# Feed-forward thirds of 6, 8 and 8 chunks, and the context's norm sum two chunks later in the first pair

## The chip, the core and the metric

The kernel runs on one core of a Trainium2 chip. The metric is device time in microseconds (us) from launch to end. TensorE (PE in the rows) multiplies matrices, VectorE (DVE) and ScalarE (ACT) work elementwise, GpSimd (POOL) adds squares, SyncE (SP) issues the weight transfers. PEld is TensorE's own loading of stationary operands.

## The reference, cut to what matters

Two layers over 512 latent tokens and 256 context tokens of width 1024. Each layer has a feed-forward block, a token mixer and a second feed-forward block, each behind a modulated RMS norm:

```python
def modulate(x, w, shift, scale):
    return rmsnorm(x, w) * (1 + scale) + shift
def swiglu(h, w_up, w_down):
    a, b = jnp.split(h @ w_up, 2, axis=-1)
    return (jax.nn.silu(a) * b) @ w_down          # hidden width 2816 = 22 x 128
x   = x   + 0.5 * g1  * swiglu(modulate(x,   nw[0], sh1, sc1), ffn1_up[l], ffn1_down[l])
ctx = ctx + 0.5 * cg1 * swiglu(modulate(ctx, nw[0], ch1, cs1), ffn1_up[l], ffn1_down[l])
# then the mixer (w_in, pooling and gated linear attention, gates, w_out) with its own norm,
# then the second feed-forward block; in the last layer ctx stops behind w_in
```

`modulation` (the shifts, scales and gates) is a matrix product of a single vector with a weight of 1024 x 9216 in each layer.

## The kernel before

Everything lies transposed: 128 channels on the partitions, the 768 tokens (512 latent, then 256 context) along a row. A width of 1024 is 8 chunks of 128 channels. Each float32 operand is held as two halves, a rounded one and the rest (`whi`, `wlo` of a weight, `hhi`, `hlo` of the normed input, `mhi`, `mlo` of the hidden layer), and each product is three matmuls: hi times hi, hi weight times lo input, lo weight times hi input.

**Phases.** `make_plan` lists the phases in order. A feed-forward block is cut into thirds of its 22 hidden chunks (`THIRDS`, line 59). Each third is an `up` phase (one pair of weight units, a and b, for each hidden chunk; a pair leaves one chunk of `mhi`, `mlo`) and a `down` phase (8 output chunks in 4 pairs of units, each unit summing over the third's chunks). The mixer is `proj`, `gates` and `out`. `fk` is the number of chunks that a down unit sums over. A unit of TensorE's work is `unit_products` (lines 1021 to 1038); its first one in a down phase waits chunk by chunk until the hidden layer is there (`m_ready`, line 1027).

**Jobs.** The modulation's product is done by VectorE beside the phases, one job for one pair: 16 multiply-adds (`mod_accumulate`, lines 1444 to 1460), then TensorE sums over the partitions (`mod_sums`, line 1099) at the end of the pair, in its queue. `make_plan` gives each phase as many jobs as it has pairs, less two in the very first phase, and none in the last down phase of a block.

**Joins.** Where a block ends and the next norm follows, the last four output units are done apart (`tail`, on TensorE lines 1187 to 1195): first all four for the latent tokens, then all four for the context, and between them TensorE sums the squares of the latent tokens (`norm_sum`, line 1077) and spreads their norm factors over the partitions (`norm_spread`, line 1091). Then follows the first pair of the next phase (`first_pair`, line 1040): its latent part, chunk k = 0 to 7, each waiting for its chunk of `hlo` (`h_ready`, line 1054), then its context part, likewise. Inside the latent part stand two steps for the context (`second_half`, lines 1148 to 1161): the sum of the context's squares and, later, the spread of its factors. There are five such joins: 1 after the first block of layer 0 (next phase `proj`), 2 after `out` of layer 0 (next `up`, with jobs), 3 after the second block of layer 0 (next `up`, with jobs), 4 after the first block of layer 1 (next `proj`), 5 after `out` of layer 1 (next `up`, latent tokens alone in two halves of 256, where the second half takes the place of the context).

**Order on the other engines.** ScalarE's queue in a join is written out in `tail` (lines 1299 to 1321): squares, the weights' rounding, the chunks of `hhi` (line 1341), and `root(ph["norm"] + 1, ...)` (line 1333), the root of the context's sum, after chunk 3 of `hhi` and ahead of chunk 4. VectorE's is in lines 1564 to 1596: `scaled` (line 1512, writes `htmp`) and `rest` (line 1522, writes `hlo`) by turns, the updates of x (line 1559), the reciprocal of the context's roots (line 1475) after chunk 4 of `hlo`, and a wait for the context's spread ahead of the first context chunk of `htmp`. Where the next phase is `proj`, a copy of the factors (line 1595) stands ahead of the last `hlo`.

Of the kernel before, what the change touches and what calls it, by code (L numbers as in the profile page):

```python
# [51 lines left out]
DC = D // P  # L52
# [3 lines left out]
MODC = N_MOD * DC  # L56
MODJ = MODC // 2
START_JOBS = 2 * DC // 2
THIRDS = ((0, 8), (8, 8), (16, 6))
SQ_ADDED = DC - 2  # L60
FIRST_BANKS = (4, 0, 1, 2)
POOL_REC = GRID_H + GRID_W
# [19 lines left out]
BOTH = ((0, SEQ), (SEQ, CTX))  # L82
# [4 lines left out]
def make_plan():  # L87
# [7 lines left out]
    def add(kind, layer, pairs, ffn=0, third=0, jobs=0, units=None, parts=BOTH, ahead=None):  # L95
        nonlocal unit, pair, job
        units = 2 * pairs if units is None else units
        plan.append(dict(kind=kind, layer=layer, ffn=ffn, third=third, unit=unit, pair=pair, parts=parts, ahead=ahead,
                         pairs=pairs, units=units, job=job if plan else job - 2, jobs=jobs))
        unit, pair, job = unit + units, pair + pairs, job + jobs  # L100

    def add_ffn(layer, ffn, jobs):
        end = layer == DEPTH - 1 and ffn == 1
        parts = LATENT if end else BOTH
        for t, (_, n) in enumerate(THIRDS):
            add("up", layer, n, ffn, t, jobs[2 * t], parts=parts)
            add("down", layer, DC // 2, ffn, t, jobs[2 * t + 1], parts=parts,
                ahead=BOTH if t == len(THIRDS) - 1 and not end else None)

    left = DEPTH * MODJ - START_JOBS  # L110
    slots = [n for _, k in THIRDS for n in (k, DC // 2)]
    for layer in range(DEPTH):
# [48 lines left out]
def build(nc, t):  # L161
# [294 lines left out]
    def jobs_before(ph):  # L456
        return min(ph["job"] + ph["jobs"], DEPTH * MODJ)

    def m_base(l, ffn, third=0):

        hidden = sum(n for _, n in THIRDS)
        return hidden * (2 * l + ffn) + DC * (l + ffn) + sum(n for _, n in THIRDS[:third])

# [4 lines left out]
    def h_base(a):  # L468


        return 2 * DC * a - DC * max(0, a - (4 * DEPTH - 2)) + DC * max(0, a - (4 * DEPTH - 1))
# [445 lines left out]
    with ctx:  # L917
# [4 lines left out]
        def _(sp):  # L922
# [32 lines left out]
            for ph in plan:  # L955
                l, kind, u0, j0 = ph["layer"], ph["kind"], ph["unit"], ph["job"]
                f0, fk = THIRDS[ph["third"]]
                up = t["ffn1_up" if ph["ffn"] == 0 else "ffn2_up"][l].rearrange("(c p) n -> p c n", p=P)
# [61 lines left out]
        def _(pe):  # L1020
# [61 lines left out]
            def norm_sum_ahead(ph, half):  # L1082
                norm_sum((ph["ahead"][half],), ph["used"] + SQ_ADDED + 2 * half, ph["sq"] + DC + half * DC // 2)

            def norm_spread(n, parts, jobs):

                pe.wait_ge(mod_done, jobs)
                pe.wait_ge(rec_ready, n + 1)
                for pt in parts:
                    for b in part_blocks(pt):  # L1090
                        mm = nc.tensor.transpose(bank(6, b * P, P), tok[:, b:b + 1].to_broadcast([P, P]), ident[:])
                mm.then_inc(bc_ready, 1)
# [55 lines left out]
            def second_half(n_ph):  # L1148


                def inside(n_pt, k):
                    before = plan[n_ph - 1]
                    if n_ph and before["ahead"]:
                        if (n_pt, k) == (0, 2):
                            norm_sum_ahead(before, 1)
                        if (n_pt, k) == (0, 4 if before["ahead"] is BOTH else DC - 1):
                            if before["ahead"] is LATENT_HALVES:
                                a = 4 * plan[n_ph]["layer"] + 3 * plan[n_ph]["ffn"]
                                pe.wait_ge(ht_ready, h_base(a) + DC)
                            norm_spread(before["norm"] + 1, before["ahead"][1:], jobs_before(before))  # L1160
                return inside
# [708 lines left out]
```

## Time and profile before

| what | value |
|---|---|
| median of 3 runs | 3251.37 us (3248.11 to 3253.08) |
| the profiled execution's own time | 3254.89 us |
| its span in the trace | 3253.1 us |
| TensorE busy | 3105.7 us, 95% of the span |
| VectorE, ScalarE, GpSimd busy | 1555.0, 836.4, 224.2 us |
| mean granted TensorE clock | 0.972 of full speed |

TensorE's share is near the whole span, so time is found where it stands idle or runs at the lower clock, and such places are looked up one by one in the timeline. A row of the timeline is one instruction or a run of alike ones; what stands in brackets is the engine's idle time ahead of it and who ended it.

### The profile page before, as it was taken

Reading aid. Unit: us, or ns where it says so; the run is one execution under the profiler, and the core shown is the slowest. Engines: PE = TensorE matmul, PEld = TensorE weight load, DVE = VectorE, ACT = ScalarE, POOL = GpSimd, SP = SyncE. Lnnn points to the kernel's source line nnn. Section 1 sums busy time; section 2 is a strip of 40 time slices with the busy share of each in tenths; the row PEclk is TensorE's granted clock in tenths of the full one; section 3 lists DMA queues with packets and bytes.
Section 4 is the critical chain, followed back from the end, with each engine's and each line's share of the span. In section 5 each row is a group of like instructions: output and inputs, shape, how many; then the busy total and the mean of one; then the engine's idle time right before and its main releaser. Section 6 shows DMA issues by size and latency. Waiting matters only on the chain.

```text
span 3253.1 us, 43346 instructions
## 1 busy us (share of the span) xinstructions
PE 3105.7 (95%) x16692; PEld 2625.9 (81%) x16692; DVE 1555.0 (48%) x2699; ACT 836.4 (26%) x1108; POOL 224.2 (7%) x213
## 2 busy tenths in 40 slices
PE   7999999999779999999999999999999779999998
PEld 4888888887568888888888888888887558888886
DVE  2565565544473336565555652222254464443333
ACT  3211111242332223112212311121234233332223
POOL 1000000107000010000000100000015000100001
PEclk9999999999789999999999999999999889999999
DMA  6334334221002214244442332212113103323331
GB/s 199 111 110 123 110 103 137 59 69 49 10 10 62 64 59 123 84 130 136 122 120 82 96 97 59 65 58 65 57 39 85 33 10 94 103 84 91 90 97 65
DMA packets 455603, 273.42 MB, mean 84 GB/s; under 512 B 9754, under 2 KB 453828, under 8 KB 455492
## 3 DMA queue, kind: packets, MB, share of 16 engines
q1 hardware_dynamic: 454404, 268.42, 28.8%
q10 hardware_dynamic: 1088, 3.47, 0.3%
q8 instruction: 75, 1.23, 0.2%
q14 instruction: 36, 0.29, 0.0%
HBM read 269.77 MB, written 2.10 MB: 84 GB/s over the span
## 4 chain that ended last, share of the span: by engine, by line
PE 89%; DVE 7%; ACT 2%; issue 1%; DMA 0%; POOL 0%; ACTq 0%; DVEq 0%; POOLq 0%
PE ps L1030 51%; PE ps L1036 26%; PE ps L1058 2%; PE ps L1178 2%; PE ps L1099 2%; DVE states L875 1%; PE ps L1183 1%; DVE hlo L1522 1%; PE ps L1138 1%; PE ps L598 1%; PE ps L569 1%; DVE htmp L1512 1%; PE ps L560 1%; PE ps L1077 1%; PE ps L523 1%
## 5 line engine op out<-in xcount | busy, mean ns | idle before, releaser
L1030 PE MATMUL ps<-hhi,whi 128*128 128x512 f32 (+1 forms) x3088 | 880.8, 353 | 0.9 <-ACT whi L1271 0.9
L1030 PE MATMUL ps<-hlo,whi 128*128 128x512 f32 (+1 forms) x3088 | 872.9, 350 | 0.0
L1441 DVE TENSOR_TENSOR wlo<-wraw,whi 128x1024 fp32r<-128x1024 f32 x371 | 461.2, 1245 | 663.3 <-ACT whi L1271 659.7
L1271 ACT ACTIVATE whi<-wraw 128x1024 fp32r<-128x1024 f32 x371 | 391.5, 1056 | 1033.7 <-PE ps L1036 999.5
L1036 PE MATMUL ps<-hhi,wlo 128*128 128x512 f32 (+1 forms) x3088 | 615.4, 350 | 6.2 <-DVE wlo L1441 6.2
L1036 PEld LDWEIGHTS ps<-hhi,wlo 128*128 128x128 f32 x3088 | 494.1, 189 | 90.7 <-DVE wlo L1441 6.9
L1030 PEld LDWEIGHTS ps<-hhi,whi 128*128 128x128 f32 x3088 | 495.5, 189 | 87.1 <-issue 2.2
L1030 PEld LDWEIGHTS ps<-hlo,whi 128*128 128x128 f32 x3088 | 495.1, 189 | 83.5 <-issue 0.5
L1456 DVE SCALAR_TENSOR_TENSOR macc<-modraw,cond,macc 128x256 f32<-128x256 f32 x896 | 365.4, 478 | 0.0
L1030 PE MATMUL ps<-mhi,whi 128*128 128x512 f32 (+1 forms) x1184 | 336.1, 351 | 2.6 <-DVE mlo L1657 1.5
L1030 PE MATMUL ps<-mlo,whi 128*128 128x512 f32 (+1 forms) x1184 | 334.2, 349 | 0.0
L1653 DVE TENSOR_TENSOR mtmp<-ps,stmp 128x512 f32<-128x512 f32 (+1 forms) x154 | 82.7, 573 | 384.6 <-ACT stmp L1392 384.6
L1036 PE MATMUL ps<-mhi,wlo 128*128 128x512 f32 (+1 forms) x1184 | 235.9, 349 | 0.0
L1030 PEld LDWEIGHTS ps<-mhi,whi 128*128 128x128 f32 x1184 | 188.8, 188 | 35.8 <-DVE mlo L1657 2.8
L1036 PEld LDWEIGHTS ps<-mhi,wlo 128*128 128x128 f32 x1184 | 188.9, 188 | 32.1
L1030 PEld LDWEIGHTS ps<-mlo,whi 128*128 128x128 f32 x1184 | 188.9, 188 | 31.9
L1392 ACT ACTIVATE stmp<-ps 128x512 f32<-128x512 f32 (+1 forms) x154 | 70.7, 504 | 557.7 <-PE ps L1036 557.6
L1667 DVE SCALAR_TENSOR_TENSOR x<-ps,gate,x 128x512 f32 (+3 forms) x156 | 89.9, 635 | 176.3 <-PE ps L1036 176.3
L1790 POOL MEMSET ssq<- 128x768 f32 x7 | 5.2, 743 | 2448.0 <-PE ps L1036 2050.7
L1657 DVE TENSOR_TENSOR mlo<-mtmp,mhi 128x768 f32 (+3 forms) x88 | 78.5, 892 | 93.3 <-ACT mhi L1396 93.3
L1396 ACT ACTIVATE mhi<-mtmp 128x768 f32 (+3 forms) x88 | 69.8, 793 | 108.4 <-DVE mtmp L1653 108.4
L1058 PE MATMUL ps<-hhi,whi 128*128 128x256 f32 (+1 forms) x240 | 87.1, 363 | 11.0 <-DVE hlo L1522 10.7
(181 smaller groups left out, 2593.7 us busy)
## 6 DMA issues: line engine op xcount, KB each, us to landing
wraw<-in_ffn_up SPq DMA_DIRECT2D x176, 512.0 KB, 3.9
modraw<-in_w_mod SPq DMA_DIRECT2D x66, 1024.0 KB, 5.2
wraw<-in_ffn_down SPq DMA_DIRECT2D x64, 512.0 KB, 3.7
wraw<-in_w_in SPq DMA_DIRECT2D x64, 512.0 KB, 4.0
wraw<-in_ffn_down SPq DMA_DIRECT2D x32, 384.0 KB, 3.1
wraw<-in_w_out SPq DMA_DIRECT2D x16, 512.0 KB, 3.7
first_mod<-in_w_mod SPq DMA_DIRECT2D x6, 1024.0 KB, 12.3
wraw<-in_w_br_pool SPq DMA_DIRECT2D x16, 256.0 KB, 2.7
```

Source lines behind the costliest of these rows:

```text
L1030: nc.tensor.matmul(o, whi[:, slot, k, :], a[:, k * NT + t0:k * NT + t0 + n], start=(k == 0 and a is hi), stop=False)
L1036: mm = nc.tensor.matmul(o, wlo[:, slot, k, :], hi[:, k * NT + t0:k * NT + t0 + n], start=False, stop=k == kk - 1)
L1058: mm = nc.tensor.matmul(o, w[:, (unit + s) % 2, k, :], a[:, k * NT + t0:k * NT + t0 + n], start=(k == 0 and w is whi and a is hhi and open ...
L1099: mm = nc.tensor.matmul(bank(6, 2 * c + h, 1), macc[:, buf, c, h * P:(h + 1) * P], ones[:, 0:1], start=True, stop=True)
L1271: nc.scalar.activation(whi[:, slot2], wraw[:, slot4], ACT.Copy).then_inc(hi_split, 1)
L1392: ins = nc.scalar.activation(stmp[:, h, pt[0]:pt[0] + pt[1]], pair_ps(buf, 0, pt), ACT.Silu)
L1396: nc.scalar.activation(mhi[:, ds((2 * i + h) * NT, c)], mtmp[:, h, 0:c], ACT.Copy).then_inc(mhi_done, 1)
L1441: nc.vector.tensor_tensor(wlo[:, slot2], wraw[:, slot4], whi[:, slot2].bitcast(F32), ALU.subtract).then_inc(lo_split, 1)
L1456: ins = nc.vector.scalar_tensor_tensor(out=macc[:, buf, c, :], in0=modraw[:, buf, k, :], scalar=cond[:, c * DC + k:c * DC + k + 1], in1=ma ...
L1653: ins = nc.vector.tensor_tensor(mtmp[:, h, pt[0]:pt[0] + pt[1]], pair_ps(buf, 1, pt), stmp[:, h, pt[0]:pt[0] + pt[1]], ALU.mult)
L1657: nc.vector.tensor_tensor(mlo[:, ds((2 * i + h) * NT, c)], mtmp[:, h, 0:c], mhi[:, ds((2 * i + h) * NT, c)].bitcast(F32), ALU.subtract).th ...
L1667: ins = nc.vector.scalar_tensor_tensor(out=x[:, ds(n * NT + t0, m)], in0=pair_ps(buf, s, (t0, m)), scalar=gate[:, ds(e * DC + n, 1)], in1= ...
```

## The change

The thirds become 6, 8 and 8 chunks, so that a block's last down phase, and with it the tail of joins 1, 3 and 4, sums over 8 chunks in place of 6, and the first over 6 in place of 8. In the first pair of all five joins the context's sum moves from ahead of chunk 2 to ahead of chunk 4. The context's spread moves from ahead of chunk 4 to ahead of chunk 6 at joins 1 to 4; at join 5 it stays ahead of chunk 7.

```diff
-THIRDS = ((0, 8), (8, 8), (16, 6))
+THIRDS = ((0, 6), (6, 8), (14, 8))
...
                     if n_ph and before["ahead"]:
-                        if (n_pt, k) == (0, 2):
+                        if (n_pt, k) == (0, 4):
                             norm_sum_ahead(before, 1)
-                        if (n_pt, k) == (0, 4 if before["ahead"] is BOTH else DC - 1):
+                        if (n_pt, k) == (0, 6 if before["ahead"] is BOTH else DC - 1):
```

TensorE's queue at join 2, in the first pair, as a piece of the difference; `ssq` is the running sum of squares, and a row with `h_ready` opens a chunk for one of the pair's two units:

```order
+L1058 MATMUL ps<-hhi,whi 128x512 [waits h_ready]
+L1058 MATMUL ps<-hlo,whi 128x512
+L1058 MATMUL ps<-hhi,wlo 128x512
 L1077 MATMUL ps<-ones,ssq 128x1 [waits sq_used]
 L1077 MATMUL ps<-ones,ssq 128x1
```

Twelve such added rows, chunks 2 and 3 for both units (the last three are shown), now stand ahead of the sum, and twelve less between the spread and the context part.

TensorE's queue at join 1, in the tail, one of the four context units (`whi_more` and `wlo_more` are the third and fourth weight slots):

```order
 L1178 MATMUL ps<-mlo,whi_more 128x256
-L1183 MATMUL ps<-mhi,wlo_more 128x256 x6
+L1178 MATMUL ps<-mhi,whi_more 128x256
+L1178 MATMUL ps<-mlo,whi_more 128x256
+L1178 MATMUL ps<-mhi,whi_more 128x256
+L1178 MATMUL ps<-mlo,whi_more 128x256
+L1183 MATMUL ps<-mhi,wlo_more 128x256 x8
```

Each unit of the tail grows from 18 to 24 matmuls.

ScalarE's queue at the same join in the changed kernel, from the square of an updated x (`sq`) over the root (`tok`) to the context's chunks of `hhi`:

```order
L1296 ACTIVATE sq<-x 128x256 [waits sq_used,ahead_x]
L1341 ACTIVATE hhi<-htmp,modv 128x512 [waits ht_ready]
L1296 ACTIVATE sq<-x 128x256 [waits sq_used,pair_free]
L1341 ACTIVATE hhi<-htmp,modv 128x512 [waits ht_ready]
L1333 ACTIVATE tok<-ps,eps 128x2 [waits var_ready]
L1341 ACTIVATE hhi<-htmp,modv 128x512 [waits ht_ready] x4
L1341 ACTIVATE hhi<-htmp,modv 128x256 [waits ht_ready] x8
```

These rows are the same before and now: nothing moved on ScalarE here, and the root, which waits for TensorE's sum (`var_ready`), stands ahead of the last four latent chunks of `hhi`.

## Rows read from the trace of the kernel before

**Rows 1.** The page: busy time by engine, and the chain that ended last.
```profile
PE 3105.7 (95%) x16692; PEld 2625.9 (81%) x16692; DVE 1555.0 (48%) x2699; ACT 836.4 (26%) x1108; POOL 224.2 (7%) x213
...
PE 89%; DVE 7%; ACT 2%; issue 1%; DMA 0%; POOL 0%; ACTq 0%; DVEq 0%; POOLq 0%
```
**Rows 2.** Waits of TensorE: line, releaser, us in total, times, longest.
```profile
PE ps L1058 <- DVE hlo L1522: 10.7, 6, 4.8
PE ps L1099 <- DVE macc L1456: 10.1, 2, 5.2
...
PE ps L1178 <- ACT whi L1284: 3.2, 4, 1.0
PE ps L1077 <- ACT sq L1296: 1.8, 3, 0.6
```
**Rows 3.** Timeline, join 2: start, us, engine, line, operation, count, idle before.
```profile
1231.80 0.40 PE L1058 MATMUL ps<-hhi,whi 128*128 128x512 f32 x1
...
1234.60 0.50 PE L1077 MATMUL ps<-ones,ssq 128*128 128x1 f32 x4
...
1236.04 0.26 ACT L1333 ACTIVATE tok<-ps,eps 128x2 f32<-128x2 f32 x1 [0.60 <-PE ps L1077]
1236.20 0.71 ACT L1341 ACTIVATE hhi<-htmp,modv 128x512 fp32r<-128x512 f32 x1
...
1236.94 0.75 DVE L1522 SCALAR_TENSOR_TENSOR hlo<-htmp,modv,hhi 128x512 fp32r<-128x512 f32 x1
...
1238.74 0.38 PE L1091 MATMUL ps<-ident,tok 128*128 128x128 f32 x2
...
1240.69 0.48 DVE L1512 SCALAR_TENSOR_TENSOR htmp<-x,amul,ps 128x256 f32<-128x256 f32 x1
...
1256.14 1.86 PE L1099 MATMUL ps<-ones,macc 128*128 128x1 f32 x8 [5.16 <-DVE macc L1456]
```
**Rows 4.** Timeline, join 3, which stands for joins 1 and 4 too.
```profile
1808.08 0.47 PE L1178 MATMUL ps<-mhi,whi 128*128 128x512 f32 x1 [0.74 <-ACT whi L1284]
...
1833.81 0.47 PE L1058 MATMUL ps<-hhi,whi 128*128 128x512 f32 x1
...
1838.25 0.61 PE L1077 MATMUL ps<-ones,sq 128*128 128x1 f32 x4 [0.62 <-ACT sq L1296]
...
1840.23 0.63 PE L1058 MATMUL ps<-hlo,whi 128*128 128x512 f32 x1
1840.66 0.63 PE L1058 MATMUL ps<-hhi,wlo 128*128 128x512 f32 x1
...
1844.04 0.48 DVE L1512 SCALAR_TENSOR_TENSOR htmp<-x,amul,ps 128x256 f32<-128x256 f32 x1
```
**Rows 5.** Timeline, the context's end at join 4, and join 5.
```profile
2435.95 0.19 PEld L1058 LDWEIGHTS ps<-hhi,whi 128*128 128x128 f32 x1 [0.20 <-DVE hlo L1522]
...
2861.37 0.38 PE L1091 MATMUL ps<-ident,tok 128*128 128x128 f32 x2
2861.79 0.48 DVE L1512 SCALAR_TENSOR_TENSOR htmp<-x,amul,ps 128x256 f32<-128x256 f32 x1 [1.29 <-PE ps L1091]
```
**Rows 6.** Stretches: length, busy (count) PE, PEld, DVE, ACT, POOL; granted clock; DMA.
```profile
1836.67:1838.70 2.03, 1.41 (x13) 1.31 (x12) 1.73 (x3) 0.92 (x2) 0.00 (x0) 1.00 1.09 371
1839.10:1842.50 3.40, 3.40 (x10) 2.62 (x9) 3.35 (x6) 2.03 (x4) 0.00 (x0) 0.50 1.19 292
1234.60:1235.86 1.26, 1.26 (x13) 1.26 (x12) 0.82 (x2) 0.84 (x2) 0.00 (x0) 1.00 1.09 387
1235.90:1239.30 3.40, 3.40 (x17) 2.76 (x18) 3.33 (x7) 2.33 (x4) 0.00 (x0) 1.00 1.16 309
2856.07:2857.30 1.23, 1.23 (x14) 1.23 (x13) 0.70 (x3) 0.66 (x2) 0.00 (x0) 1.00 0.00 0
2857.30:2860.70 3.40, 3.40 (x27) 3.12 (x27) 2.73 (x7) 2.08 (x5) 0.00 (x0) 1.00 0.02 5
```
**Rows 7.** Timeline, the first unit of a down phase that sums over 6 chunks, layer 1.
```profile
2364.24 0.62 PE L1030 MATMUL ps<-mhi,whi 128*128 128x512 f32 x2 [0.68 <-DVE mlo L1657]
```

## The prediction

> **What bounds the kernel now.** I read the page first. TensorE is busy 95% of the span and makes 89% of the chain that ended last [rows 1], so what moves the time is TensorE standing idle or running at its lower clock. The number of products does not change: 22 hidden chunks are cut otherwise. Next I read TensorE's waits [rows 2]. Four of them belong to the joins: for `hlo` in the first pairs 10.7 us, for the modulation's multiply-adds 10.1 us in two waits, for a rounded weight 3.2 us in four, for squares 1.8 us in three. Then the timeline of the joins, where the reader is to see who sets the pace.
>
> At join 2, where the tail sums over 8 chunks already, the first pair starts at 1231.80. Two chunks later, at 1234.60, the context's sum stands ready to run and does not wait. ScalarE's root follows at 1236.04, chunk 4 of `hhi` at 1236.20, chunk 4 of `hlo` at 1236.94 [rows 3]. TensorE does chunks 2 and 3 meanwhile, so this chain costs it nothing. The spread is at 1238.74, VectorE's first context chunk of `htmp` at 1240.69, and from there VectorE paces the rest: TensorE waits 5.16 us at 1256.14 for the job that VectorE begins only behind its last chunk of `hlo` [rows 3]. So what delays that first context chunk delays the end of the join, one for one. At joins 1, 4 and 5 the same holds without a job: at 2435.95 the weights of a context chunk wait 0.20 us for `hlo` [rows 5].
>
> At joins 1, 3 and 4 the tail is shorter, and three things are paid there that join 2 does not pay. TensorE waits 0.74 us for a weight in the tail, and 0.62 us in the sum for the last square [rows 4]. Behind a sum that took 2.03 us with that wait, the granted clock is 0.50 for 3.4 us, which is 1.2 GHz; behind the 1.26 us at join 2 and the 1.23 us at join 5 it stays 1.00, 2.4 GHz [rows 6].
>
> **The change part by part.** *Thirds.* The deeper tail at joins 1, 3 and 4 makes TensorE later against VectorE and ScalarE, as at join 2, so the 0.74 us and the 0.62 us go. *The hidden layer's last chunk:* a down phase over 6 chunks waits 0.68 us in its first unit for the last `mlo` at layer 1's first block [rows 7]; that phase now sums over 8, and the wait goes. In the first thirds, where 6 chunks now stand, the blocks with jobs have `mod_sums` between the pair and the down phase as cover, as the last thirds of layer 0 have it now; without it the wait would be this 0.68 us each. Layer 1's second block has none, and keeps its wait in another third. I take -0.7. *Jobs* are dealt out otherwise, 28 and 30 a block as before, all beside products. The first down phase's gates need 12 finished jobs and find exactly 12, the last ended by VectorE itself just ahead: nothing, or the 5.2 us of a job's wait [rows 2] if it came late.
>
> *The sum.* It now runs between chunks 3 and 4. ScalarE's queue holds the root ahead of chunk 4 of `hhi`, and that root waits for the sum. So TensorE, behind the sum, waits for root, `hhi` and `hlo` of the very chunk that it wants next. The chain from the rows of join 2: 0.18 from the sum's end (1235.86 [rows 6]) to the root, 0.16 to `hhi`, 0.71 for it, 0.03, and 0.75 for `hlo` [rows 3], and an allowance of 0.05 to TensorE's start: 1.9 us, now with nothing to do on TensorE beside it. Queued behind are all of its products; behind the root on ScalarE stand twelve chunks of `hhi`, and VectorE waits for those.
>
> *From the first pair's start to the first context chunk of `htmp`.* Four chunks at 1.40 each (two took 2.80, 1231.80 to 1234.60 [rows 3]) are 5.6, and 0.2 for chunk 3, whose `hlo` is late by that much; the sum 1.26 [rows 6]; the new wait 1.9; chunks 4 and 5 another 2.8; from the spread's start to `htmp` 0.42 (2861.37 to 2861.79 [rows 5]). That is 12.2 us at the full clock. Today it is 8.9 at join 2 (1240.69 - 1231.80 [rows 3]) and 10.2 at join 3 (1844.04 - 1833.81 [rows 4]); joins 1 and 4 are like join 3, within 0.2 us. So +3.3 at join 2, +2.0 at each of the other three, less the 0.74 of the tail: +1.3 each.
>
> *The clock.* The sum and the wait behind it make a stretch of 3.2 us of little work. The nearest rows are the 2.03 us of the three joins, each followed by the low clock, and the 1.26, which was not [rows 6]. I take the low clock at all four. At the lower level a 512-column step takes 0.43 us (1840.23 to 1840.66 [rows 4]) in place of 0.233 (a twelfth of 2.80), so 3.4 us of it cost at most 3.4 x (1 - 0.233/0.43) = 1.55 us, if it falls wholly on chunks 4 and 5, and less if it begins within the wait. Bounds 0 and 1.55; I take 1.2.
> The Trainium skill, "TensorE: Matmul & The Clock Gate", Terms, puts the penalty at the throttled time times (1 - K/N); at the half rate that would be an estimate of 1.7 us for such a stretch. The trace gives 1.55, since each step also has a part that does not shrink with the clock; by that rule the sum below would be at most 0.8 us higher. The row decides.
>
> *Join 5.* Chunks are 256 columns wide. From the sum's start at 2856.07 [rows 6] to the spread at 2861.37 [rows 5] it takes 5.3 us. Then: chunks 2 and 3 with the late `hlo` of chunk 3 1.9, sum 1.23, the chain with half-wide `hhi` and `hlo` 1.4, and for chunks 4 to 6 an estimate of 2.6 (three times a `scaled` and a `rest` of half width, 0.48 and some 0.4): 7.1, so +1.8, and 0.9 more at the low clock.
>
> Sum: join 2 3.3 + 1.2 = 4.5; joins 1, 3 and 4 3 x (1.3 + 1.2) = 7.5; join 5 2.7; less 0.7: **+14.0 us**. Against the profiled execution's own 3254.89 that is 3268.9; that execution lies 3.5 us above the median, so I put it on 3251.4: **3265 us**.
>
> **The rivals.** *The low clock does not come* behind the new wait. Then the same sum is 3.3 + 3.9 + 1.8 - 0.7 = +8.3, 3260. For it: in joins 2 and 5 the sum alone did not bring it. Against it: the new stretch is longer than any of the three that did.
> *VectorE catches up:* the 1.9 us shows, but the context part has slack, so that a late first `htmp` costs nothing further. Then four waits of 1.9 and one of 1.4 make 9.0, less three times 0.74 and 0.62, less 0.7: +4.2, 3256, within 0.2%. Against it: 5.16 us and 0.20 us of TensorE waiting on VectorE at the ends [rows 3, 5]. For it: at 0.20 us the two are nearly level at joins 1 and 4.
> *The other side: faster.* If ScalarE had chunk 4 of `hhi` done before it comes to the root, no new wait arises, and only what goes is left: at three joins 0.74 + 0.62 + 1.55, and 0.7, together -9.4, 3242. It decides at one point, whether root or `hhi` comes first on ScalarE. Against it: today's rows have the root first, 0.16 us ahead [rows 3], and nothing moved there.
> *That nothing moves* is excluded by TensorE's order, in which twelve products pass the sum at every join.
>
> **How the numbers follow.** What a measurement of this kernel can tell from no change is about 0.2%, 6.5 us. Low clock at most joins: 68%, 3265, from 3261 to 3271. No low clock: 17%, 3260, just past the bound, so 12 of these 17 count as slower. VectorE catches up: 10%, 3256, same. Faster: 5%, 3242. Together slower 0.80, same 0.15, faster 0.05. The range 3256 to 3271 leaves out the faster case, the top of the first (a low stretch of twice the length, or one more behind the latent sum of join 1) and part of the third.
>
> **What would show it.** In the changed profile each first pair of joins 1 to 4 has, behind the sum, an idle time of TensorE of some 1.9 us ended by VectorE's `hlo` (line 1058), with the root, `hhi` and `hlo` in between; the waits on line 1178 for `whi` fall from four to one, those of line 1077 for `sq` of line 1296 vanish, and the one at the first unit of layer 1's last down phases goes. The first context `htmp` comes 12 to 14 us after the pair's start. The waits for `macc` stay near 5 us each, since both sides shift. Wrong would be a chunk 4 that starts right behind the sum, or a wait there with no later context part.

## The result, and the profile after

The changed kernel takes 3270.61 us in the median of 4 runs (3268.94 to 3271.19); the kernel before took 3251.09 (3248.11 to 3253.08, 4 runs). The ratio is 1.0059, with a 95% interval of 1.0046 to 1.0071: slower by 19.5 us, where 14 were forecast (3265, range 3256 to 3271). Between the two profiled executions, 3254.89 and 3270.34, the difference is 15.45 us.

The page of the changed kernel, busy time by engine and the chain:

```profile
PE 3114.7 (95%) x16692; PEld 2634.1 (81%) x16692; DVE 1552.1 (47%) x2699; ACT 835.8 (26%) x1108; POOL 222.5 (7%) x213
...
PE 89%; DVE 7%; ACT 2%; issue 1%; DMA 0%; POOL 0%; ACTq 0%; DVEq 0%; POOLq 0%
```

Little is to be seen there beside [rows 1]: the same matmuls, for which TensorE is busy 9.0 us longer, and shares of the span and the chain that are all but the same. TensorE's waits tell more; each row is line, releaser, us in total, times, longest:

```profile
PE ps L1058 <- DVE hlo L1522: 21.6, 21, 4.8
...
PE ps L1099 <- DVE macc L1456: 10.4, 2, 5.2
...
PE ps L1178 <- ACT whi L1284: 1.0, 1, 1.0
PE ps L1030 <- DVE mlo L1657: 0.8, 1, 0.8
```

Beside [rows 2], the waits for `whi` in the tails fell from four to one, those of line 1077 for `sq` of line 1296 are gone from the list, those for the hidden layer's `mlo` at line 1657 fell from two (1.5 us) to one, and those for the modulation's multiply-adds stayed. The waits for `hlo` in the first pairs doubled, from 10.7 to 21.6 us. Where they stand, the timeline of join 2 shows:

```profile
1232.45 0.40 PE L1058 MATMUL ps<-hhi,whi 128*128 128x512 f32 x1
...
1236.90 0.75 DVE L1512 SCALAR_TENSOR_TENSOR htmp<-x,amul,ps 128x512 f32<-128x512 f32 x1
...
1238.42 0.50 PE L1077 MATMUL ps<-ones,ssq 128*128 128x1 f32 x4
...
1238.78 1.03 PE L1077 MATMUL ps<-ones,sq 128*128 128x1 f32 x8
1239.85 0.26 ACT L1333 ACTIVATE tok<-ps,eps 128x2 f32<-128x2 f32 x1 [3.78 <-PE ps L1077]
1240.01 1.32 ACT L1341 ACTIVATE hhi<-htmp,modv 128x512 fp32r<-128x512 f32 x2
1240.76 0.75 DVE L1522 SCALAR_TENSOR_TENSOR hlo<-htmp,modv,hhi 128x512 fp32r<-128x512 f32 x1 [3.11 <-ACT hhi L1341]
...
1241.57 0.50 PE L1058 MATMUL ps<-hhi,whi 128*128 128x512 f32 x1 [1.75 <-DVE hlo L1522]
...
1246.44 0.48 DVE L1512 SCALAR_TENSOR_TENSOR htmp<-x,amul,ps 128x256 f32<-128x256 f32 x1 [2.04 <-PE ps L1091]
...
1261.90 1.86 PE L1099 MATMUL ps<-ones,macc 128*128 128x1 f32 x8 [5.22 <-DVE macc L1456]
1263.63 0.77 PE L1030 MATMUL ps<-hhi,whi 128*128 128x512 f32 x1
```

Read it beside [rows 3]. All three engines stand: TensorE has nothing between its sum and chunk 4 (idle 1.75), ScalarE stood 3.78 us ahead of the root, although chunk 4's `htmp` was written from 1236.90 to 1237.65, and VectorE 3.11 us ahead of the `hlo` of that chunk. From the root to `hhi` it is 0.16 and from there to `hlo` 0.75 (0.16 and 0.74 in [rows 3]), and 0.81 from there to TensorE. The steps are as long as before, but TensorE now has no work beside them.

The granted clock behind the wait at joins 1, 2 and 3, at the end of join 4, and at join 5 (columns as in [rows 6]):

```profile
669.00:672.40 3.40, 3.40 (x10) 2.71 (x10) 1.40 (x3) 0.72 (x1) 0.00 (x0) 0.50 0.00 0
1242.40:1245.80 3.40, 3.40 (x10) 2.66 (x9) 1.97 (x3) 1.37 (x2) 0.00 (x0) 0.50 1.15 321
1848.30:1851.70 3.40, 3.40 (x15) 2.63 (x16) 2.83 (x6) 1.45 (x2) 0.00 (x0) 1.00 1.12 336
2443.90:2447.30 3.40, 3.40 (x16) 3.40 (x17) 1.69 (x2) 1.06 (x1) 0.00 (x0) 0.50 0.57 174
2870.60:2880.80 10.20, 8.18 (x36) 7.78 (x37) 6.61 (x16) 4.24 (x10) 0.00 (x0) 0.50 0.00 0
```

The low level comes at joins 1 and 2 right behind the wait, at join 4 only 3.4 us from the end of the pair, at join 3 not at all, and at join 5 it stays for 10.2 us.

This table is worked out from the timelines: the length of each first pair, from its first matmul to the first matmul of the next unit (us), and the median times. The kernels below the first two are those of the experiments.

| kernel | join 1 | join 2 | join 3 | join 4 | join 5 | sum | median time |
|---|---|---|---|---|---|---|---|
| before | 20.99 | 26.07 | 27.35 | 20.86 | 17.04 | 112.3 | 3251.1 |
| changed | 24.73 | 31.18 | 29.69 | 24.60 | 20.71 | 130.9 | 3270.6 |
| thirds alone | 19.66 | 26.08 | 26.09 | 19.66 | 17.03 | 108.5 | 3243.6 |
| move alone | 26.11 | 31.15 | 31.76 | 26.99 | 20.69 | 136.7 | 3276.2 |
| root later | 21.30 | 27.72 | 27.72 | 21.31 | 17.33 | 115.4 | 3250.3 |
| spread alone moved | 20.92 | 27.34 | 27.34 | 20.92 | 17.04 | 113.6 | 3244.4 |
| sum at chunk 3 | 22.56 | 27.90 | 27.90 | 22.28 | 18.88 | 119.5 | 3252.0 |
| wait filled | 23.26 | 29.67 | 29.68 | 23.25 | 19.13 | 125.0 | 3259.9 |
| late jobs | 19.66 | 19.06 | 19.07 | 19.66 | 17.04 | 94.5 | 3226.3 |

The first two lines give the account of the 15.45 us: the first pairs take 18.6 us more, all else 3.1 less.

### The profile page after: what moved, and what is told of

Read it like the earlier page. It is cut to its first block, busy times and chain, and to the rows that moved or that the text cites. A ratio compares the mean times of both kernels' runs of the same rounds, so it can differ in the third digit from the quotient of the medians.

```text
span 3268.6 us, 43304 instructions
## 1 busy us (share of the span) xinstructions
PE 3114.7 (95%) x16692; PEld 2634.1 (81%) x16692; DVE 1552.1 (47%) x2699; ACT 835.8 (26%) x1108; POOL 222.5 (7%) x213
## 4 chain that ended last, share of the span: by engine, by line
PE 89%; DVE 7%; ACT 2%; issue 1%; DMA 0%; POOL 0%; ACTq 0%; DVEq 0%; POOLq 0%
PE ps L1030 50%; PE ps L1036 25%; PE ps L1178 3%; PE ps L1058 2%; PE ps L1099 2%; PE ps L1183 1%; DVE states L875 1%; DVE hlo L1522 1%; PE ps L1138 1%; PE ps L598 1%; PE ps L569 1%; DVE htmp L1512 1%; PE ps L1077 1%; PE ps L560 1%; PE ps L523 1%
## 5 line engine op out<-in xcount | busy, mean ns | idle before, releaser
L1030 PE MATMUL ps<-mhi,whi 128*128 128x512 f32 x1136 | 323.7, 351 | 2.0 <-DVE mlo L1686 1.2
L1030 PE MATMUL ps<-mlo,whi 128*128 128x512 f32 x1136 | 321.8, 350 | 0.0
L1036 PE MATMUL ps<-mhi,wlo 128*128 128x512 f32 x1136 | 227.4, 349 | 0.0
L1030 PEld LDWEIGHTS ps<-mhi,whi 128*128 128x128 f32 x1136 | 181.4, 188 | 33.8 <-DVE mlo L1686 1.9
L1036 PEld LDWEIGHTS ps<-mhi,wlo 128*128 128x128 f32 x1136 | 181.5, 188 | 31.0
L1030 PEld LDWEIGHTS ps<-mlo,whi 128*128 128x128 f32 x1136 | 181.4, 188 | 30.8
L1058 PE MATMUL ps<-hhi,whi 128*128 128x256 f32 (+1 forms) x240 | 91.2, 380 | 22.0 <-DVE hlo L1522 21.6
L1713 POOL TENSOR_TENSOR ssq<-ssq,sq 128x768 f32<-128x768 f32 (+2 forms) x52 | 84.1, 1618 | 202.2 <-ACT sq L1296 99.8
```

The lines of the kernel that those rows point to most:

```text
L1030: nc.tensor.matmul(o, whi[:, slot, k, :], a[:, k * NT + t0:k * NT + t0 + n], start=(k == 0 and a is hi), stop=False)
L1036: mm = nc.tensor.matmul(o, wlo[:, slot, k, :], hi[:, k * NT + t0:k * NT + t0 + n], start=False, stop=k == kk - 1)
L1058: mm = nc.tensor.matmul(o, w[:, (unit + s) % 2, k, :], a[:, k * NT + t0:k * NT + t0 + n], start=(k == 0 and w is whi and a is hhi and open ...
L1713: nc.gpsimd.tensor_tensor(ssq[:, t0:t0 + c], ssq[:, t0:t0 + c], sq[:, j % 2, t0:t0 + c], ALU.add).then_inc(sq_used, 1)
```

## The experiments

The theory: behind the context's sum TensorE must wait for root, `hhi` and `hlo` of the chunk that it wants next, since ScalarE's queue holds the root ahead of that chunk; this delays VectorE's first context chunk of `htmp`, and with it the join's end, and brings the low clock. The thirds by themselves gain. Rivals: the thirds cost; or the later place of sum and spread costs by itself; or VectorE catches up. Line numbers in a run's rows are those of its own kernel, a few lines on where its edit added lines.

### Thirds alone

The sum stays at chunk 2, the spread at chunk 4.

```diff
-THIRDS = ((0, 8), (8, 8), (16, 6))
+THIRDS = ((0, 6), (6, 8), (14, 8))
```

> Thirds of 6, 8 and 8, with the context's sum at chunk 2 and its spread at chunk 4 as before. Theory (the move of the sum costs, the thirds gain): the three tails lose their wait of 0.74 us for a weight, the three sums their 0.62 us for a square and the low clock behind them (up to 1.55 us), and 0.7 us goes at the hidden layer's last chunk: about -9.4 us against the kernel before, 3242 us. Rival (the thirds themselves cost, through deeper tails or jobs dealt out otherwise): 3255 us or more. Half-way case: the waits go but the low clock comes all the same, -4.8 us, 3246 us.

Measured: 3243.59 us (3240.98 to 3248.10, 8 runs), ratio 0.9975 with an interval of 0.9965 to 0.9986. The thirds gain 7.5 to 8 us, and the rival that they cost falls. But only 3.8 of it lies in the first pairs (table), where 6.5 were expected (three times 0.62 and 1.55); in the traces another 3.3 lie in the phases that lead up to joins 1, 3 and 4, where the waits for `whi` and `mlo` were. VectorE's first context chunk of `htmp` comes 8.9 us behind the pair's start at all four joins, as at join 2 before: below that VectorE sets the time, so a square's wait and a low clock that together cost TensorE up to 2.2 us by the forecast's bound give back 1.3.

### The move alone

```diff
-THIRDS = ((0, 6), (6, 8), (14, 8))
+THIRDS = ((0, 8), (8, 8), (16, 6))
```

The edit is against the changed kernel.

> Thirds of 8, 8 and 6 as before, with the context's sum at chunk 4 and its spread at chunk 6. Theory: TensorE waits 1.9 us behind the sum at each of joins 1 to 4 and the five joins together take the 18.6 us more that they take in the changed kernel's trace, without the 2.9 us that the thirds give back ahead of the joins: 3270 to 3274 us. Rival (the thirds cost, the move does not): 3251 us.

Measured: 3276.18 us (3275.92 to 3282.13, 5 runs), ratio 1.0077 (1.0063 to 1.0091). So the move is the whole loss, and it is 2 us above the expected 3270 to 3274. What was overlooked stands in the timeline of join 4, TensorE alone:

```profile
2434.37 0.50 PE L1058 MATMUL ps<-hhi,whi 128*128 128x512 f32 x1 [0.41 <-DVE hlo L1522]
...
2436.61 0.50 PE L1058 MATMUL ps<-hhi,whi 128*128 128x512 f32 x1 [0.58 <-DVE hlo L1522]
...
2441.26 0.79 PE L1058 MATMUL ps<-hhi,whi 128*128 128x512 f32 x1 [1.75 <-DVE hlo L1522]
```

Behind a tail over 6 chunks TensorE is early, and with the sum out of the way it runs into VectorE at chunks 2 and 3 as well, 1.0 us ahead of the 1.75 behind the sum. The deeper tail of the new thirds takes most of that away: the two parts of the change are not independent.

### The root later on ScalarE

The whole change, and ScalarE takes the root behind chunk 5 of `hhi`; VectorE's reciprocal goes back one chunk.

```diff
-                root(ph["norm"] + 1, ph["ahead"][1:])
-                for i in range(4, 2 * DC):
+                norm_chunk(ph, 4)
+                norm_chunk(ph, 5)
+                root(ph["norm"] + 1, ph["ahead"][1:])
+                for i in range(6, 2 * DC):
                     norm_chunk(ph, i)
...
-                reciprocals(ph["norm"] + 1, ph["ahead"][1:])
                 norm_chunk(ph, 6)
+                reciprocals(ph["norm"] + 1, ph["ahead"][1:])
                 norm_chunk(ph, 7)
```

> The changed kernel, with ScalarE's root of the context's sum moved behind chunk 5 of hhi (it stood ahead of chunk 4) and VectorE's reciprocal moved one chunk of htmp and hlo back. Theory (the new wait of root, hhi and hlo is what costs): TensorE runs from the sum straight into chunk 4, the first context htmp stands about 10.1 us behind the first pair's start (12.5 to 14 in the changed kernel), and the time falls by some 20 us to about 3250 us. Rival (the sum's later place costs by itself, or the spread's): 3262 us or more.

Measured: 3250.32 us (3243.34 to 3255.38, 11 runs), 20.3 us below the changed kernel, as the theory has it (3250). The timeline of join 2:

```profile
1228.47 0.50 PE L1077 MATMUL ps<-ones,ssq 128*128 128x1 f32 x4
1228.83 1.03 PE L1077 MATMUL ps<-ones,sq 128*128 128x1 f32 x8
...
1229.72 0.48 PE L1058 MATMUL ps<-hhi,whi 128*128 128x512 f32 x1
1229.90 0.26 ACT L1335 ACTIVATE tok<-ps,eps 128x2 f32<-128x2 f32 x1 [1.44 <-PE ps L1077]
...
1233.02 0.48 DVE L1514 SCALAR_TENSOR_TENSOR htmp<-x,amul,ps 128x256 f32<-128x256 f32 x1 [1.36 <-PE ps L1091]
```

Chunk 4 (1229.72) now starts ahead of the root (1229.90), with no idle time; the same sum at the same place makes no wait on TensorE. So the root's place in ScalarE's order makes 20 of the 27 us by which the median of the changed kernel stands above that of the thirds alone. In the first pairs it makes 15.5 of 22.4 (table); the remainder of both numbers, 4.8 and 4.6 us, lies outside the first pairs, and these runs do not show its cause. The context's `htmp` comes 10.5 us behind the pair's start (1222.49), 10.1 expected.

### The spread alone moved

New thirds, the sum back at chunk 2, the spread at chunk 6.

```diff
-                        if (n_pt, k) == (0, 4):
+                        if (n_pt, k) == (0, 2):
                             norm_sum_ahead(before, 1)
```

> New thirds, the context's sum at chunk 2 as before, its spread at chunk 6. There is no wait behind the sum; the spread alone comes two chunks (2.8 us) later at joins 1 to 4. Theory (the joins' ends go by VectorE's first context chunk, one for one): 11.2 us above the kernel with the new thirds alone, so near 3253 us. Rival (VectorE catches up, and a later first context chunk costs little): within 3 us of the kernel with the new thirds alone.

Measured: 3244.40 us (3242.92 to 3246.43, 8 runs), 0.8 above the thirds alone. The expectation of 11.2 us failed; the rival's number (within 3 us) came, but not by its reason, as the rows of join 2 show. First with the thirds alone, then with the spread moved:

```profile
1224.51 0.40 PE L1058 MATMUL ps<-hhi,whi 128*128 128x512 f32 x1
...
1231.45 0.38 PE L1091 MATMUL ps<-ident,tok 128*128 128x128 f32 x2
...
1233.40 0.48 DVE L1512 SCALAR_TENSOR_TENSOR htmp<-x,amul,ps 128x256 f32<-128x256 f32 x1
```

```profile
1225.04 0.40 PE L1058 MATMUL ps<-hhi,whi 128*128 128x512 f32 x1
...
1234.78 0.38 PE L1091 MATMUL ps<-ident,tok 128*128 128x128 f32 x2
...
1235.20 0.48 DVE L1512 SCALAR_TENSOR_TENSOR htmp<-x,amul,ps 128x256 f32<-128x256 f32 x1 [1.37 <-PE ps L1091]
```

From the pair's start the spread comes 2.80 us later (6.94 to 9.74), the first context `htmp` only 1.27 (8.89 to 10.16). With the thirds alone VectorE does not wait for the spread at all: it comes to the context 1.95 us behind it, and 0.42 is what the spread itself needs, so 1.53 us were to spare. I had taken the spread for the start of the chain, and its start is VectorE's first context chunk. From there the chain does go one for one: the pairs of joins 1 to 4 are each 1.25 or 1.26 us longer. Of these 5.0 us only 0.8 are left in the median; in the two traces the remainder of the program takes 4.2 us less, with less time at the low clock (the mean granted clock is 0.976 for 0.974). Why it does was not settled.

With the root moved, the sum's place at chunk 4 costs little by itself: that kernel's first pairs are 1.8 us longer in all than these (115.4 and 113.6).

### The sum at chunk 3

```diff
-                        if (n_pt, k) == (0, 4):
+                        if (n_pt, k) == (0, 3):
```

> The changed kernel with the context's sum at chunk 3 in place of 4; the spread stays at chunk 6. Theory (what counts is how much of root, hhi and hlo, 1.9 us, TensorE can cover with the chunks it still has): behind the sum chunk 3 covers 1.4 us, so a wait of some 0.5 us is left at joins 1 to 4 and some 0.7 at join 5: 2.7 us above the kernel with the spread alone moved, 3247 us, and up to 3253 us if the low clock comes behind it. Rival (the sum's place costs by the chunk): half-way between that kernel's 3244 and the changed kernel's 3271, 3257 us.

Measured: 3252.04 us (3250.00 to 3255.87, 11 runs). The plain waits came as expected: at joins 2 and 3 the first context `htmp` stands at 10.71 and the pair takes 27.90, each 0.56 more than with the spread alone moved. The row of TensorE behind chunk 3 at join 2:

```profile
1234.54 0.48 PE L1058 MATMUL ps<-hhi,whi 128*128 128x512 f32 x1
...
1236.43 0.50 PE L1058 MATMUL ps<-hhi,whi 128*128 128x512 f32 x1 [0.25 <-DVE hlo L1522]
```

Here TensorE starts chunk 3 at once and waits 0.25 us ahead of chunk 4: most of the 1.75 is covered (a wait of 0.5 was expected). At joins 1 and 4 a low stretch of 3.4 us stands at the end of the pair and at join 5 one in its middle, and they are 1.4 to 1.8 us longer; with that the five pairs are 6.0 us longer and the median 7.6, the upper end of the theory's span. The rival's 3257 is not reached.

### The wait filled

The changed kernel, and behind each context sum products with a weight of zeros, which add nothing.

```diff
-                        if s == 0:
-                            inside(n_pt, k)
+                        if s == 0 and inside(n_pt, k):
+                            o = pair_ps(buf, s, LATENT[0])[:, t0:t0 + n] if halves else pair_ps(buf, s, pt)
+                            for f in range(16 if halves else 8):
+                                nc.tensor.matmul(o, zeros[:], hhi[:, f % 4 * NT + t0:f % 4 * NT + t0 + n], start=False,
+                                                 stop=False, skip_group_check=True)
...
+                    return bool(n_ph and plan[n_ph - 1]["ahead"] and (n_pt, k) == (0, 4))
...
```

> The changed kernel, and behind each of the five context sums TensorE does eight products of 512 columns (sixteen of 256 at join 5) with a weight of zeros into the bank of the pair, 1.9 us of work in the place of the wait; the sums stay the same. Theory (the low clock comes from the idle stretch): the first pairs of joins 1, 2 and 4 lose the low clock behind the wait, 1.4 us each, and join 5 its 10.2 us at the low clock, some 1 us: 3265 us. Rival (the low clock does not hang on this stretch): no change, 3271 us; if the products delay chunk 4, 3273 us.

Measured: 3259.88 us (3253.98 to 3262.89, 7 runs), 10.7 us less than the changed kernel, with more work, and 5 us below the 3265 expected. The timeline of join 2, and two stretches behind the products, at joins 2 and 5:

```profile
1231.59 1.03 PE L1081 MATMUL ps<-ones,sq 128*128 128x1 f32 x8
1232.49 2.12 PE L1055 MATMUL ps<-hhi,zeros 128*128 128x512 f32 x8
1234.44 0.44 PE L1062 MATMUL ps<-hhi,whi 128*128 128x512 f32 x1
```

```profile
1235.00:1238.40 3.40, 3.40 (x17) 2.63 (x16) 2.83 (x6) 1.58 (x3) 0.00 (x0) 1.00 1.14 322
2856.00:2866.00 10.00, 9.03 (x69) 8.21 (x69) 7.23 (x18) 4.68 (x11) 0.00 (x0) 1.00 0.01 2
```

Chunk 4 starts 9.18 us behind the pair's start (1225.26), in the changed kernel 9.12, so the delay is no smaller; but the granted clock behind it is 1.00, and the first pairs are 5.9 us shorter in all: 1.47, 1.51 and 1.35 at joins 1, 2 and 4, 1.58 at join 5, about nothing at join 3, which had no low stretch to lose. At joins 1, 2 and 4 that is the price of one low stretch in this change. At join 5 it is a net figure, as the sixteen products start chunk 4 there 0.55 us later (6.69 and 6.13 behind the pair's start). The Trainium skill, "TensorE: Matmul & The Clock Gate", Terms, would by its (1 - K/N) give 1.7 us for 3.4 us at half rate, as an estimate; these rows have 1.35 to 1.51.

The other 4.8 us of the median are not found in the first pairs. In the two profiled executions the first part of layer 0's mixer, from join 1 to the first pair of `gates`, takes 262.86 and 256.68 us, the changed kernel ahead of the filled one (whose profiled execution, 3253.98, is the fastest of its seven):

```profile
683.12:945.98 262.86, 220.94 (x1121) 178.79 (x1121) 123.73 (x189) 76.94 (x106) 79.12 (x94) 0.89 0.15 40
```

```profile
682.12:938.80 256.68, 214.20 (x1122) 174.37 (x1121) 123.66 (x189) 76.98 (x106) 79.52 (x94) 0.93 0.16 41
```

The work is the same, the granted clock 0.89 and 0.93. Over the nine traces the granted clock of this part is 0.88 to 0.90 in the three kernels that have a low stretch in the middle of join 1 (before, changed, move alone) and 0.91 to 0.93 in the six others. Whether the one brings the other is not shown, and why the low stretches are fewer here was not settled.

### Late jobs, a version that beats both

The thirds alone, and the jobs of a phase behind a norm begin at its third pair. `mod_sums` then has no sum at the end of the first pair.

```diff
+        late = not plan or bool(jobs and plan[-1]["ahead"])
...
-                         pairs=pairs, units=units, job=job if plan else job - 2, jobs=jobs))
+                         pairs=pairs, units=units, job=job - 2 if late else job, jobs=jobs, late=late,
+                         job_layer=int(job >= MODJ)))
...
-                room = n if not first else n - 2 if s == 0 else n
+                room = n - 2 if s == 0 else n
...
-        j0 = 1 if ph is plan[0] else 0
+        j0 = 1 if ph["late"] else 0
...
```

> The kernel with the new thirds alone, and the jobs of the first phases behind a norm with jobs (joins 2 and 3) begin at the third pair; two jobs each go to later phases. Theory (the wait for the job at the end of the first pair is 5.2 us at joins 2 and 3, with 6.8 us at the low clock around it that cost up to 3.1 us): -10 to -16 us against 3243.6, so 3228 to 3234 us. Rival (VectorE's next work, the split of the weight, is late in its place): 3240 us or more.

Measured: 3226.29 us (3224.39 to 3228.43, 5 runs), ratio 0.9929 to the kernel before (0.9916 to 0.9943), and 17.3 us below the thirds alone, where 10 to 16 were expected. The end of the first pair at join 2, first with the thirds alone, then with late jobs:

```profile
1243.37 0.28 PE L1058 MATMUL ps<-hhi,wlo 128*128 128x256 f32 x1
1248.86 1.86 PE L1099 MATMUL ps<-ones,macc 128*128 128x1 f32 x8 [5.22 <-DVE macc L1456]
1250.59 0.77 PE L1030 MATMUL ps<-hhi,whi 128*128 128x512 f32 x1
```

```profile
1240.82 0.28 PE L1060 MATMUL ps<-hhi,wlo 128*128 128x256 f32 x1
1241.04 0.59 PE L1032 MATMUL ps<-hhi,whi 128*128 128x512 f32 x2
```

The wait of 5.2 us, the sum behind it and the low clock around it are gone at both joins. The first pairs are 7.0 us shorter each (table), 14.0 of the 17.3. TensorE's list of waits has none for line 1099's multiply-adds any more, so the jobs that went to later phases show no wait there.

## Why the prediction was right, and where its sizes were off

**The new wait.** Forecast 1.9 us at joins 1 to 4, ended by `hlo` with root and `hhi` in between; the trace has 1.75 us of idle time, and chunk 4 starts 9.12 us behind the pair's start where it starts at 7.23 with the root moved, a delay of 1.9. The root moved behind two chunks of `hhi` takes the wait away, and with it 15.5 us in the first pairs and 20 in the median. The forecast's faster rival hung on this very order, and the row [rows 3] that spoke against it decided.

**From the first context `htmp` to the end, one for one.** This step carries the sum, and the runs show it plainly. At joins 2 and 3, where a job ends the pair (us from the pair's start, from the timelines):

| kernel, join | first context `htmp` | end of the pair | difference |
|---|---|---|---|
| before, 2 | 8.89 | 26.07 | 17.18 |
| spread alone moved, 2 and 3 | 10.16 | 27.34 | 17.18 |
| root later, 2 | 10.53 | 27.72 | 17.19 |
| sum at chunk 3, 2 and 3 | 10.71 | 27.90 | 17.19 |
| changed, 3 | 12.50 | 29.69 | 17.19 |
| changed, 2 | 13.99 | 31.18 | 17.19 |

In two pairs that a job ends the difference is further off: at join 3 it is 17.12 before and 17.09 with the move alone. The rival that VectorE catches up falls by this table. At joins 1 and 4 the remainder is 10.77, and longer only where a low stretch lies in it (12.21 at join 4 of the changed kernel, 11.83 and 11.55 with the sum at chunk 3). The forecast had the `htmp` at 12.2 us at the full clock and 13.4 with the low clock; it stands at 12.4 to 12.5 at joins 3 and 4 and 14.0 at joins 1 and 2.

**The clock.** Forecast: low at joins 1 to 4, 1.2 us each, and 0.9 at join 5. It came right behind the wait at two joins, at the end of the pair at a third, not at join 3, and for 10.2 us at join 5. One such stretch costs 1.35 to 1.51, between the 1.2 taken and the bound of 1.55, and join 5 cost 1.6 or more. The forecast had one place too many and too low a price, and that the two about cancelled is luck: 5.9 measured by filling the wait, 5.7 forecast. Its "at most 0.8 us higher" is counted from the bound of 1.55; counted from the 1.2 that stands in the sum, the same estimate is 2 us higher at joins 1 to 4 alone.

**By joins.** The first pairs were forecast 16.8 us longer (4.5 at join 2, 2.7 at join 5, 3.2 at each other, of which 0.74 went to the tail); they are 18.6 longer, 5.1, 3.7, and 3.7, 2.3 and 3.7. Outside them 2.9 us less was forecast, 3.1 less came, and the waits that were to go (`whi`, `sq`, the hidden layer's last `mlo`) went. But that the two numbers meet is in part luck: the phases that lead up to joins 1, 3 and 4, where those waits stood, give 2.2 (0.28 more, 0.40 and 2.08 less), and the last 0.9 is left over from differences of up to 1.8 us either way in other stretches, such as 1.5 less in the part of layer 0's mixer where the change moves nothing.

**The size.** Against the profiled execution the sum was 14.0 and the difference 15.45. On the medians it is 19.5. The term that was too small in the sum is the first pairs, 16.8 for 18.6; the step that missed by more is the last one, where the difference was laid on the median of before. That execution of before lies 3.8 us above its median, at a mean granted clock of 0.972, the lowest that the runs of before have (0.972 to 0.976), while the changed kernel's lies 0.3 below its own. The two traces thus lie 4 us closer together than the medians, and a sum made against one execution inherits its clock. In which stretches the other executions of before save these 4 us stays open, as one of them alone was traced.

**The thirds' part.** The forecast's faster rival had 9.4 us for it; alone it gave 7.5 to 8. The term that was too large is the square's wait with its low clock, 2.2 us a join in the rival and 1.2 to 1.3 in the pairs.

## What to carry to other kernels

A step that is moved later on one engine can run into a dependent step that kept its place on another: ask for each engine that answers to the moved step what its queue holds behind the answer, and whether the moving engine needs that next. Look for the one instruction from which the remainder of a stage has a fixed length (here VectorE's first context chunk, 17.19 us from the end of a pair that a job ends), and price every edit by how far it moves that instruction, not the step ahead of it, which may have slack. Where a change's two halves have opposite signs, run them apart: here the thirds alone with jobs begun later give 3226 us, while the whole change gives 3271.

## What the runs showed of the hardware that was not expected

- Filling a wait of 1.9 us with eight products of zeros made the program faster by 10.7 us, 5.9 of it in the first pairs, although the chunk behind the wait started no earlier: at joins 1 and 2 the granted clock behind the filled wait stayed 1.00 where it had been 0.50.
- The same 1.75 us of idle time, behind the same sum, was followed by the low clock at join 2 and not at join 3 of one execution. The 2.03 us of [rows 6] had led me to expect it each time.
- One and the same kernel (before, in the 38 runs beside the experiments) took 3244.9 to 3256.7 us, with mean granted clocks from 0.976 down to 0.972; the two go together with a correlation of -0.89, about 1.9 us for each 0.001. In the traces of the nine kernels the first part of layer 0's mixer, in which the change moves nothing, takes 256.7 to 264.4 us. Differences of a few us between single executions of this kernel say nothing of a change.
